# A decoder layer on eight cores: query products turned round, and six of the eight gate units in a row behind the near values

## The chip, the cores and the metric

One Trainium2 chip, eight cores, one launch. Each core computes 64 of the 512 tokens of the layer by itself; nothing is exchanged between cores. The metric is the device time of the slowest core in microseconds. Spans of the profile run from the first to the last instruction of one core.

## The reference

One layer, batch 1, 512 tokens, width 1024, all in float32:

```python
h = rms_norm(x, pre_mix_norm)
proj = h @ w_in                                    # 1024 x 8704
attn_cols, hg_cols, gate_cols = split(proj)        # 4608 | 2048 | 2048
y_attn = attention_branch(attn_cols, rel_bias)     # 3 groups, dilation 1, 4, 16, window 128, 512, 2048
y_hgrn = hgrn2_branch(hg_cols, lb, hgrn_norm)      # gated linear recurrence, 4 heads of 128, chunks of 32
gates = sigmoid(gate_cols).reshape(.., 2, 1024)
merged = gates[0] * (y_attn @ w_branch_attn) + gates[1] * (y_hgrn @ w_branch_hgrn)
x = x + rms_norm(merged @ w_out, post_mix_norm)
h = rms_norm(x, pre_ffn_norm)
x = x + rms_norm(conv_ffn(h), post_ffn_norm)       # up 1024 x 5632, causal conv of width 3, gelu gate, down 2816 x 1024
```

The three attention groups have 8 heads of 64 each; head slot j of the three groups is merged by softmax denominators, which is one softmax over all keys of the three groups.

## The kernel before

**Work of a core.** A core needs keys and recurrence inputs of its whole past (512 tokens, zero padded), but queries, gates and everything behind them only for its 64 tokens and two more ahead of them (`QN` = 66, the halo of the convolution).

**Units.** The weights are a stream of 75 units of 1 MB (128 partitions by 2048 float32). `UNITS` gives their order; PE handles one after the other, and ScalarE (ACT) and VectorE (DVE) run loops over the same list, each with its own reads behind each unit, strictly in that order. F and I (forget gate and values of the recurrence), HQ (its queries), K1, K2, K0 (keys of the groups), Q1, Q2, Q0 (queries), V0 (the near values of group 0), OG (output gate of the recurrence), each in two units; G (the merge gates) in eight; V1, V2 (values of the other groups) in two each; BH, BA (branch projections) two each; WO (output projection) four; U (up) 22 and D (down) 11. Before, the order is F I HQ K1 Q1 K2 Q2 K0 Q0 V0 OG G0..G7 V1 V2 BH BA .. WO U/D, and a down unit follows its up pair four pairs later (`DOWN_LAG`).

**Products.** Past units (F, I, K, V0) are float32 products made of three products in a faster format: weights and activations are split into a high and a low part. ACT makes the high part of a unit (`high_part`, L547, one copy of 128x2048 into one of the `w_hi` slots), DVE the low part (`low_part`, L722, raw minus high, in place), and PE runs `three` (L1033, products at L1036 to L1038). Query units (`query_unit`, L1180) do the same with the 66 activation columns stationary and 512 weight columns moving, or, for the units that `whole_weights` names, four float32 products on the unsplit weights (L1203). Their results have queries on partitions, so they are turned back by PE transposes (`turn`, L1244, L1246) for queries, OG, the merged branches, the norm and each up pair. Down units (`down_unit`, L1217) keep the 64 activation columns stationary (L1238 to L1241), and a folding product at the end (L1427) adds two partial sums. `values_unit` (L1141) is different: it weighs tokens (`weigh_tokens`, L1157) and then projects (`project`, L1166) with 64 weight columns stationary and 68 columns moving, heads by turns in the lower and upper half of the output partitions.

**Order around the change.** On DVE and ACT, `low_until(split_ahead(n))` and `high_until(...)` stand at the head of the loop body of unit n (before G0) and split two units ahead; behind them come the reads of unit n. Three `w_hi` slots (`BASE_HI`) and three extra ones later allow it. F0 and F1 have the longest work behind them on DVE: `forget` for two heads each (L774 to L782), the lines of the bias table behind F0, and the decayed keys behind F1 (L858 to L862). SyncE issues the weight loads in unit order (L469); the load of unit n waits until the unit that had its slot is done. Four base slots take turns; seven extra ones open when other tensors of the same memory are dead: `AFTER_OUT` (recurrence output done), `AFTER_SCORES`, `AFTER_PAST` (V0 done), `AFTER_PV` (V2 done), `AFTER_GATES`. GpSimd loads the three norm weights and the residual `x2` behind V2, and does the roots of the norms.

Of the kernel before, what the change touches and what calls it, by code (L numbers as in the profile page):

```python
# [38 lines left out]
HH = 4  # L39
# [87 lines left out]
TURN_BANK = {"HQ": 3, "Q1": 7, "Q2": 7, "Q0": 3, "OG": 3}  # L127


def reader(q):  # L130

    name = UNITS[FILLS[q][0]][0]
    return "act" if name[0] in "IVGU" or name in ("Q0", "Q1", "Q2") else "dve"
# [18 lines left out]
WHOLE = (("G", 1), ("G", 3), ("D", PAIRS - 1))  # L152


def whole_weights(n):

    name, i = UNITS[n]
    return name in VALUES + ("BA",) or name in ("WO", "U") and i % 2 == 1 or (name, i) in WHOLE


def split_count(n):

    return sum(not whole_weights(m) for m in range(n + 1))
# [21 lines left out]
HI, HI_BEFORE, _ = slot_plan(BASE_HI, EXTRA_HI, whole_weights)  # L185


QUARTERS = {AT["V1", 0]: AT["BH", 0], AT["V1", 1]: AT["BH", 1], AT["V2", 0]: AT["WO", 0], AT["V2", 1]: AT["WO", 2]}


def split_ahead(n):

    if n < AT["BH", 0]:
        return min(n + (2 if n < HI_AFTER_PAST - 2 else 3), AT["G", 7])
    if n < AT["WO", 3]:
        return AT["WO", 2] if n < AT["BH", 1] else AT["U", 0] if n < AT["WO", 2] else AT["U", 2]
    if n >= AT["U", 2 * PAIRS - 2] and n < AT["D", PAIRS - 1 - DOWN_LAG]:
        return AT["D", PAIRS - 2]
    return min(N_UNITS - 1, n + 5)
# [3 lines left out]
HQ_AFTER, STATE_AFTER, INTRA_AFTER, OUT_AFTER = AT["K1", 0], AT["K1", 1], AT["Q1", 0], AT["K2", 0]  # L203
ONORM_AFTER = AT["K2", 1]
# [34 lines left out]
def build(nc, A):  # L239
    ctx = ExitStack()  # L240
    with ctx:
# [131 lines left out]
        def per_query(b, n):  # L373
            return ps[:, b, 0:n * QN].rearrange("p (n t) -> p n t", n=n)
# [1157 lines left out]
```

## Time and profile before

| | us |
|---|---|
| median of 3 runs | 379.45 (377.38 to 398.45) |
| the profiled execution | 377.52 |
| its span, slowest core | 375.7 |
| spans of the eight cores | 372.7 to 375.7 |
| PE busy / DVE busy / ACT busy | 359.9 / 260.5 / 177.5 |
| loads from memory | 86.3 MB |

A row of the page names the line, the engine, what is written and read, the count, the busy time and the idle time ahead of it with what ended it. PE work shows as records; a float32 product makes two, a product of the split parts makes one. Records are pipelined, so the pace is the distance between their starts and not the length of one. The chain is followed back from the last instruction to whatever released each step.

### The profile page before, as it was taken

To read this page: it belongs to the slowest core of one execution; us is meant where nothing else is said; L and a number is where in the kernel's file an instruction comes from. 1 tells how busy PE (TensorE), PEld (TensorE's weight loads), DVE (VectorE), ACT (ScalarE), POOL (GpSimd) and SP (SyncE) were. 2 spreads that over 40 slices of the span, in tenths; PEclk is the share of its full clock that TensorE was granted. 3 is DMA by queue.
4 is the path that set the end of the run, shared out by engine and by line. 5 is a ranking of instruction groups with operands and counts; after the bars stand their busy time and mean duration, and the time that the engine had idled before them with its cause. 6 is when DMAs were issued, how large, how long until landed. Compare 5 with 4: busy or idle time off the path is not lost.

```text
span 375.7 us, 5490 instructions; the slowest of 8 cores (372.7 to 375.7 us)
## 1 busy us (share of the span) xinstructions
PE 359.9 (96%) x2132; PEld 246.1 (66%) x2132; DVE 260.5 (69%) x349; ACT 177.5 (47%) x215; POOL 18.2 (5%) x30
## 2 busy tenths in 40 slices
PE   6999999899999999999999999999999999999972
PEld 2678899688868878878655888544444455555530
DVE  3674999756189345987897466463757999989934
ACT  3872325452052226344983556223347576776411
POOL 0001056000000010000000000200000000000000
PEclk9999699999999899999999999999999999999988
DMA  6992308953332499799999934599999999998000
GB/s 157 264 326 95 113 4 204 248 194 113 112 133 92 140 302 338 276 297 323 306 325 347 343 145 177 178 271 350 335 347 338 340 352 331 348 345 322 1 0 28
DMA packets 14313, 86.95 MB, mean 231 GB/s; under 512 B 1880, under 2 KB 2008, under 8 KB 4816
## 3 DMA queue, kind: packets, MB, share of 16 engines
q1 hardware_dynamic: 13088, 83.56, 66.5%
q0 software_dynamic: 1056, 2.95, 3.9%
q8 instruction: 17, 0.28, 0.3%
q10 hardware_dynamic: 144, 0.10, 0.1%
q14 instruction: 8, 0.07, 0.1%
HBM read 86.31 MB, written 0.28 MB: 230 GB/s over the span
## 4 chain that ended last, share of the span: by engine, by line
PE 77%; DVE 13%; DMA 3%; ACT 2%; SPq 2%; issue 1%; DVEq 0%; ACTq 0%
PE ps L1036 15%; PE ps L1037 14%; PE ps L1038 14%; PE ps L1203 14%; PE ps L1157 5%; DVE w_lo L722 4%; DMA raw<-in_stream 3%; PE ps L1166 3%; PE ps L1239 2%; PE ps L1241 2%; SPq L478 1%; PE ps L1287 1%; PE ps L1246 1%; PE ps L1093 1%; DVE suffix L777 1%; PE ps L1226 1%
## 5 line engine op out<-in xcount | busy, mean ns | idle before, releaser
L722 DVE TENSOR_TENSOR w_lo<-raw,w_hi 128x2048 fp32r<-128x2048 f32 (+1 forms) x51 | 110.5, 2167 | 25.4 <-ACT w_hi L547 21.6
L547 ACT ACTIVATE w_hi<-raw 128x2048 fp32r<-128x2048 f32 x47 | 90.0, 1915 | 31.0 <-PE ps L1038 17.8
L1203 PE MATMUL ps<-raw,late_whole 128*66 128x512 f32 x120 | 53.8, 592 | 0.0
L1036 PE MATMUL ps<-w_hi,act_hi 128*66 128x512 f32 x116 | 48.5, 418 | 1.6 <-DVE w_lo L722 1.1
L1036 PE MATMUL ps<-xw_hi,w_hi 128*128 128x512 f32 (+1 forms) x128 | 48.0, 375 | 0.1
L1037 PE MATMUL ps<-xw_lo,w_hi 128*128 128x512 f32 (+1 forms) x128 | 46.9, 367 | 0.0
L1038 PE MATMUL ps<-xw_hi,w_lo 128*128 128x512 f32 (+1 forms) x128 | 46.8, 365 | 0.0
L1037 PE MATMUL ps<-w_lo,act_hi 128*66 128x512 f32 x116 | 45.6, 393 | 0.0
L1038 PE MATMUL ps<-w_hi,act_lo 128*66 128x512 f32 x116 | 45.5, 392 | 0.0
L1203 PEld LDWEIGHTS ps<-raw,late_whole 128*66 128x66 f32 x120 | 15.8, 138 | 27.2 <-issue 26.8
L1036 PE MATMUL ps<-w_hi,xw_hi 128*128 128x256 f32 (+1 forms) x96 | 28.3, 295 | 0.0
L1036 PEld LDWEIGHTS ps<-xw_hi,w_hi 128*128 128x128 f32 x128 | 24.5, 192 | 5.3 <-issue 0.7
L1038 PE MATMUL ps<-w_hi,xw_lo 128*128 128x256 f32 (+1 forms) x96 | 28.0, 292 | 0.0
L1037 PE MATMUL ps<-w_lo,xw_hi 128*128 128x256 f32 (+1 forms) x96 | 28.0, 292 | 0.0
L1038 PEld LDWEIGHTS ps<-xw_hi,w_lo 128*128 128x128 f32 x128 | 24.6, 192 | 4.0
L1037 PEld LDWEIGHTS ps<-xw_lo,w_hi 128*128 128x128 f32 x128 | 24.5, 192 | 3.9 <-issue 0.2
L1036 PEld LDWEIGHTS ps<-w_hi,act_hi 128*66 128x66 f32 x116 | 15.8, 137 | 13.0 <-issue 2.6
L1037 PEld LDWEIGHTS ps<-w_lo,act_hi 128*66 128x66 f32 x116 | 15.9, 137 | 10.8 <-issue 1.7
L1038 PEld LDWEIGHTS ps<-w_hi,act_lo 128*66 128x66 f32 x116 | 15.8, 136 | 10.9
L1239 PE MATMUL ps<-w_lo,a_hl 128*64 128x512 f32 x40 | 18.5, 470 | 2.5 <-DVE a_hl L1013 2.5
L1036 PEld LDWEIGHTS ps<-w_hi,xw_hi 128*128 128x128 f32 (+1 forms) x96 | 18.5, 193 | 0.8 <-issue 0.8
L1037 PEld LDWEIGHTS ps<-w_lo,xw_hi 128*128 128x128 f32 (+1 forms) x96 | 18.5, 193 | 0.0
(202 smaller groups left out, 485.1 us busy)
## 6 DMA issues: line engine op xcount, KB each, us to landing
raw<-in_stream SPq DMA_DIRECT2D x73, 1024.0 KB, 11.5
x_raw<-in_xT SPq DMA_DIRECT2D x8, 256.0 KB, 7.7
x_tok<-in_xt SPq DMA_DIRECT2D x1, 2048.0 KB, 17.8
raw<-in_stream SPq DMA_DIRECT2D x4, 256.0 KB, 7.8
raw<-in_stream SPq DMA_DIRECT2D x2, 512.0 KB, 12.1
table<-lines_scratch POOLq DMA_DIRECT2D x8, 128.0 KB, 9.3
table<-lines_scratch POOLq DMA_DIRECT2D x4, 194.0 KB, 8.1
con<-in_consts SPq DMA_DIRECT2D x1, 338.5 KB, 13.2
```

What stands on the lines that cost most here:

```text
L478: sp.dma_start(x_raw[:, k, :], A["xT"][:, k, :]).then_inc(x_landed[k], 16)
L547: tell(act.activation(w_hi[HI[n]][:, :], raw[SLOT[n]][:, :], ACT.Copy), hi_done)
L722: tell(dve.tensor_tensor(w_lo[SLOT[n]][:, cols], raw[SLOT[n]][:, cols], w_hi[HI[n]][:, cols].bitcast(F32), ALU.subtract), lo_done)
L777: run(dve.tensor_tensor_scan(suffix[:, 0:past], HF[:, h, past:0:-1], zero[:, :].to_broadcast([P, past]), 1.0, ALU.mult, ALU.add))
L1036: pe.matmul(dst, w[0], m[0], start=first and i == 0, stop=False)
L1037: pe.matmul(dst, w[0], m[1], start=False, stop=False)
L1038: ins = pe.matmul(dst, w[1], m[0], start=False, stop=last and i == len(pairs) - 1)
L1157: ins = pe.matmul(z_half(m, r // 2)[:, r % 2, :, :], x_tok[:, r, P * tile:P * (tile + 1)], PT12[:, g, :, r, :], start=True, stop=True)
L1166: ins = pe.matmul(head_values(h), raw[SLOT[n]][:, at + HD * h:at + HD * (h + 1)], z[m % 2][:, h, :, :], start=m == 0 and h < 2, stop=False ...
L1203: ins = pe.matmul(ps[0:QN, bank_of(*FILLS[q]), :], src[:, k, cols], raw[SLOT[n]][:, 512 * k:512 * k + 512], start=name == "BA" and k == 0, ...
L1239: ins = pe.matmul(ps[0:OWN, 6 + half, :], a[:, 0:OWN], lo, start=False, stop=False, skip_group_check=True)
L1241: ins = pe.matmul(ps[:, 6 + half, :], a, hi, start=False, stop=False, skip_group_check=True)
```

## The change

- **Query and down units are turned round.** Each is 32 float32 products per unit with 64 weight columns stationary and the 66 (down: 64) activation columns moving, in alternating halves of the output partitions. Results have features on partitions; the turns, the split activations (`act_hi`, `act_lo`, `yh_hi`, `a_hl` and others), `whole_weights` and the fold go. Only the past units are still split (`plain` names all others).
- **Norms and gates** work on the turned layout: sums of squares become PE products with ones, and per-token factors are spread over partitions by a product with a diagonal (`rs_diag`, `spread_norm`). The result is turned once at the end, and `x2` once at U5.
- **Order.** OG stands behind K2, ahead of Q2; G4 and G5 stand ahead of V0, the other six gate units in a row behind it; a down unit follows its pair two pairs later.
- **Splits.** Two `w_hi` slots in place of three. `SPLIT_AT` names the unit at whose head ACT and DVE split a later past unit: two units ahead, but never before the unit behind the one that last had the slot.
- **Slots of the stream.** Five base slots, thirteen extra ones.
- **Exponentials.** All eight heads at V0_0, where two heads per unit were done before; turns of probabilities behind V0_0, V0_1 and G6.
- **GpSimd** loads `x2` and one norm weight, in place of four tensors.

```diff
-UNITS = [(n, i) for n in ("F", "I", "HQ", "K1", "Q1", "K2", "Q2", "K0", "Q0", "V0", "OG") for i in range(2)]
-UNITS += [("G", i) for i in range(8)] + [(n, i) for n in VALUES for i in range(2)]
+UNITS = [(n, i) for n in ("F", "I", "HQ", "K1", "Q1", "K2", "OG", "Q2", "K0", "Q0") for i in range(2)]
+UNITS += [("G", 4), ("G", 5), ("V0", 0), ("V0", 1)] + [("G", i) for i in (6, 7, 0, 1, 2, 3)]
+UNITS += [(n, i) for n in VALUES for i in range(2)]
...
-DOWN_LAG = 4
+DOWN_LAG = 2
...
-BASE_SLOTS = 4
-AFTER_OUT, AFTER_SCORES, AFTER_PAST, AFTER_PV, AFTER_GATES = 14, 22, 27, 42, 47
-EXTRA_SLOTS = {AFTER_OUT: 4, AFTER_OUT + 1: 5, AFTER_PAST: 6, AFTER_SCORES: 7, AFTER_SCORES + 1: 8, AFTER_PV: 9, AFTER_GATES: 10}
+BASE_SLOTS = 5
+AFTER_OUT, AFTER_SCORES, AFTER_PAST, AFTER_PV = 16, 25, 32, 48
+EXTRA_SLOTS = {AFTER_OUT: 5, AFTER_OUT + 1: 6, AFTER_SCORES: 7, AFTER_SCORES + 1: 8}
+EXTRA_SLOTS.update({AFTER_PAST + i: 9 + i for i in range(6)})
+EXTRA_SLOTS.update({AFTER_PV + i: 15 + i for i in range(3)})
...
-BASE_HI = 3
-HI_AFTER_PAST, HI_AFTER_PV = 22, 44
-EXTRA_HI = {HI_AFTER_PAST: 3, HI_AFTER_PAST + 2: 4, HI_AFTER_PV: 5}
+HI_SLOTS = 2
+def plain(n):
+    return UNITS[n][0] not in PAST
...
+SPLIT_AT = {max(n - 2, HI_BEFORE[n] + 1): n for n in range(2, N_UNITS) if not plain(n)}
...
-EXP_AFTER = {AT["V0", 1] + i: (2 * i, 2 * i + 1) for i in range(HEADS // 2)}
-TRANSPOSE_AFTER = {AT["OG", 1] + pair: pair for pair in range(HEADS // 2)}
+EXP_AT = AT["V0", 0]
+TRANSPOSE_AFTER = {AT["V0", 0]: (0,), AT["V0", 1]: (1, 2), AT["G", 6]: (3,)}
...
-                if n < AT["G", 0]:
-                    low_until(split_ahead(n))
+                if n in SPLIT_AT:
+                    low_part(SPLIT_AT[n])
...
+                if n == YH_AFTER:
+                    dve.wait_ge(rstd_ready, 4)
+                    tell(dve.tensor_tensor(rs_diag[:, :, :], ident[0:QN, 0:QN].unsqueeze(1).to_broadcast([QN, HH, QN]),
+                                           rs[:, :].unsqueeze(2).to_broadcast([QN, HH, QN]), ALU.mult), o_diag)
+                    run(dve.tensor_tensor(sl[:, :, :], sl[:, :, :], o_raw[:, :, :], ALU.mult))
+                    dve.wait_ge(o_rows, 1)
+                    tell(dve.tensor_tensor(yh[:, :, :], sl[:, :, :], per_query(5, HH), ALU.mult), yh_ready)
...
-                three(ps[0:QN, bank_of(*FILLS[q]), :],
-                      [((hi[:, 4 * half + k, cols], lo[:, 4 * half + k, cols]), weights(n, 4, k, slice(0, 512))) for k in range(4)],
-                      first=half == 0, last=whole or half == 1).then_inc(unit_done, 1)
+                for k in range(4):
+                    for t in range(8):
+                        at = 512 * k + HD * t
+                        ins = pe.matmul(per_query(bank_of(*FILLS[q]), 4)[HD * (t % 2):HD * (t % 2) + HD, t // 2, :],
+                                        raw[SLOT[n]][:, at:at + HD], src[:, first + k, cols],
+                                        start=half == 0 and k == 0 and t < 2, stop=False, skip_group_check=True)
+                ins.then_inc(unit_done, 1)
...
             def down_unit(n, i):
...
+                pe.wait_ge(a_ready, 2 * i + 2)
                 for half in range(2):
                     for f in range(2):
...
+                        for t in range(8):
+                            at = 1024 * f + 512 * half + HD * t
+                            ins = pe.matmul(y_tiles(half)[HD * (t % 2):HD * (t % 2) + HD, t // 2, :], raw[SLOT[n]][:, at:at + HD],
+                                            a_raw[i % 3][:, f, :], start=i == 0 and f == 0 and t < 2, stop=False, skip_group_check=True)
```

## Rows read from the trace of the kernel before

**Rows 1.** The page: span, GB/s in 40 slices of 9.4 us, and the chain.
```profile
span 375.7 us, 5490 instructions; the slowest of 8 cores (372.7 to 375.7 us)
...
GB/s 157 264 326 95 113 4 204 248 194 113 112 133 92 140 302 338 276 297 323 306 325 347 343 145 177 178 271 350 335 347 338 340 352 331 348 345 322 1 0 28
...
PE 77%; DVE 13%; DMA 3%; ACT 2%; SPq 2%; issue 1%; DVEq 0%; ACTq 0%
```

**Rows 2.** Windows; last three columns: granted clock, DMA share, GB/s.
```profile
17.00:125.00 108.00, 106.81 (x627) 89.52 (x626) 74.92 (x90) 39.63 (x40) 13.09 (x17) 0.97 0.47 146
125.00:177.00 52.00, 51.21 (x452) 43.11 (x451) 34.96 (x35) 21.07 (x18) 1.04 (x1) 0.97 0.91 294
...
216.00:238.00 22.00, 21.83 (x319) 19.59 (x315) 14.63 (x25) 13.54 (x24) 0.00 (x0) 1.00 0.43 159
...
300.00:340.00 40.00, 40.00 (x158) 21.00 (x157) 36.88 (x50) 29.08 (x31) 0.00 (x0) 1.00 1.00 344
```

**Rows 3.** The chain in order of time, up and down units: start, length.
```profile
304.00 0.23 PE ps L1036
...
306.32 3.44 PE ps L1203 x8
...
314.63 3.44 PE ps L1203 x8
```

**Rows 4.** The chain, stage behind F0 and F1.
```profile
40.47 0.70 DVE HF L833
...
50.47 2.30 DVE w_lo L722
52.79 0.70 DVE HF L833
...
65.92 2.30 DVE w_lo L722
```

**Rows 5.** Instructions of line L1166: shortest, median, longest in ns.
```profile
L1166 PE MATMUL ps<-z,raw x256: 222/223/274, 210.9 to 237.6; 128*64 128x68 f32 x128
```

**Rows 6.** Timeline of PE in the value stage.
```profile
212.78 0.69 PE L1166 MATMUL ps<-z,raw 128*64 128x68 f32 x16
```

**Rows 7.** The chain: sums behind K2_1, scores of group 1, value stage.
```profile
137.24 0.42 PE ps L1394 x8
...
148.88 1.08 PE ps L1334 x64
...
210.98 0.63 PE ps L1166 x16
211.60 1.12 PE ps L1157 x8
```

**Rows 8.** The chain, the tail.
```profile
366.71 1.94 PE ps L1427 x4
...
372.12 0.75 DVE out_sb L1028
```

**Rows 9.** Windows: I0 and I1, recurrence output, one K0 unit, the value stage.
```profile
41.40:66.60 25.20, 25.20 (x193) 25.19 (x193) 23.64 (x42) 10.98 (x13) 11.55 (x15) 0.91 0.39 94
...
120.70:124.46 3.76, 3.76 (x38) 3.76 (x36) 1.67 (x3) 0.00 (x0) 0.00 (x0) 1.00 0.00 0
...
149.90:155.33 5.43, 5.43 (x52) 5.43 (x49) 5.16 (x9) 0.76 (x1) 0.00 (x0) 1.00 1.00 368
...
208.98:237.80 28.82, 28.59 (x418) 25.74 (x416) 18.55 (x32) 18.73 (x33) 0.00 (x0) 1.00 0.57 207
```

**Rows 10.** Timeline of DVE, the low part behind the state work.
```profile
107.31 2.29 DVE L722 TENSOR_TENSOR w_lo<-raw,w_hi 128x2048 fp32r<-128x2048 f32 x1
```

**Rows 11.** Loads issued from 122 to 125 us: count, KB, us to landing.
```profile
raw<-in_stream SPq DMA_DIRECT2D x1, 1024.0 KB, 7.2
```

**Rows 12.** Window over two heads' exponentials (line L610 alone).
```profile
180.10:181.66 1.56, 1.52 (x4) 1.00 0.97 373
```

**Rows 13.** Waits of the loads' queue, 216 to 239 us: total, times, longest.
```profile
SPq L469 <- PE ps L1166: 27.3, 4, 6.9
```

More of the change, by code:

```diff
@@ L232 @@
 _at = 0
-for _n, _w in (("ident", P), ("keys", KEYS), ("halo", 1), ("causal", CH), ("fold", QN)):
+for _n, _w in (("ident", P), ("keys", KEYS), ("halo", 1), ("causal", CH)):
     CON[_n] = (_at, _w)
@@ L350, in build @@
         o_raw = place("o_raw", [P, HH, QN])
-        yh_hi, yh_lo = [place(n, [P, HH, QN], F32R) for n in ("yh_hi", "yh_lo")]
         ya = place("ya", [P, HH, RES * QJ])
@@ L769, in _ @@
             tell(dve.tensor_copy(rstd_b[:, :], ps[:, 4, :]), rstd_b_ready)
+            run(dve.tensor_scalar(half_b[:, :], rstd_b[:, Q0:], 0.5, None, ALU.mult))
             def forget(h):
@@ L990, in _ @@
-                    dve.wait_ge(x2_sq, 1)
-                    root(ss[:, 2:3], var[0:QN, 0:1], DM)
-                    tell(dve.tensor_tensor(rs2[:, :], rs2[:, :], c("halo")[0:QN, :], ALU.mult), rs2_ready)
+                        tiles = slice(4 * half, 4 * half + 4)
+                        run(dve.tensor_tensor(w_out_pre[:, tiles, :], w_out_pre[:, tiles, :], bc(rows, 4), ALU.mult))
+                        tell(dve.tensor_tensor(h2[:, tiles, :], w_out_pre[:, tiles, :], x_pre[:, tiles, :], ALU.add), h2_ready)
@@ new lines, in _ @@
+                    run(dve.tensor_tensor(w_out[:, :, :], w_out[:, :, :], bc(rows, KC), ALU.mult))
+                    tell(dve.tensor_tensor(x2[:, :, :], w_out[:, :, :], x2[:, :, :], ALU.add), x2_ready)
+                if n == NORM2_SUMS:
+                    dve.wait_ge(norm_sums, 2)
+                    root(ps[0:QN, 4, 0:1], DM)
+                    dve.wait_ge(rstd_ready, roots[0])
+                    tell(dve.tensor_scalar(rs_diag[:, 0, :], ident[0:QN, 0:QN], rs[:, 0:1], c("halo")[0:QN, :], ALU.mult, ALU.mult), norm_diag)
@@ new lines, in down_unit, with sum_squares @@
+                    if i == PAIRS - 1:
+                        ins.then_inc(half_done, 1)
+                if i < PAIRS - 1:
+                    ins.then_inc(unit_done, 1)
+            def sum_squares(bank, squares, tiles, first=True, last=True):
+                rows = squares.shape[2]
+                for t in tiles:
+                    ins = pe.matmul(ps[0:rows, bank, 0:2], squares[:, t, :], ones[:, 0:2], start=first and t == tiles[0],
+                                    stop=last and t == tiles[-1])
+                return ins
@@ L1266, in transpose_keys, with spread_norm @@
+            def spread_norm(count):
+                pe.wait_ge(norm_diag, count)
+                pe.matmul(ps[:, 5, 0:QN], ones[0:QN, :], rs_diag[:, 0, :], start=True, stop=True).then_inc(norm_rows, 1)
             def transpose_keys(t):
@@ new lines, in _ @@
+                if n == AT["WO", 3]:
+                    pe.wait_ge(wo_sq, 1)
+                    sum_squares(4, x_sq2, range(4), last=False)
+                    pe.wait_ge(wo_sq, 2)
+                    sum_squares(4, x_sq2, range(4, 8), first=False).then_inc(norm_sums, 1)
+                    keep_warm(1, 3)
+                    spread_norm(1)
+                if n == NORM2_SUMS:
+                    pe.wait_ge(x2_sq, 1)
+                    sum_squares(4, x_sq2, range(8)).then_inc(norm_sums, 1)
@@ new lines, in _ @@
+                if n == NORM2_ROWS:
+                    spread_norm(2)
+                if n == X2_TURN:
+                    for t in range(KC):
+                        ins = pe.transpose(ps[0:OWN, 3 + t // 4, P * (t % 4):P * (t % 4) + P], x2[:, t, HALO:], ident)
+                    ins.then_inc(x2_turned, 1)
+            squares = y_sq[:, :, :, :].rearrange("p f n t -> p (f n) t")
+            pe.wait_ge(x2_kept, 1)
+            for half in range(2):
+                pe.wait_ge(y_kept, half + 1)
+                for t in range(4):
+                    ins = pe.transpose(ps[0:OWN, 4 + half, P * t:P * t + P], y[:, half, t, :], ident)
+                ins.then_inc(y_turned, 1)
+                pe.wait_ge(y_squared, half + 1)
+                ins = sum_squares(3, squares, range(4 * half, 4 * half + 4), first=half == 0, last=half == 1)
```

562 lines of the change are left out of this document (180 added, 382 removed).

## The prediction

> **What bounds the kernel now.** I read the page first: the span is 375.7 us, all eight cores lie within 3 us of it, and the chain that ended last lies on TensorE (PE) for 77% and on VectorE (DVE) for 13%; the GB/s of the slices show loads that trickle in the first third, run full, have a hole, and run full to their end [rows 1]. The windows put numbers to that: DMA share 0.47 from 17 to 125 us, 0.91 from 125 to 177 us, 0.43 from 216 to 238 us, and 1.00 at 344 GB/s from 300 to 340 us, with PE busy for all of those 40 us [rows 2]. So the late kernel has two bounds that nearly touch. A weight unit is 1,024 KB, 1.049 MB: 3.05 us at 344 GB/s. Two up units and a down unit take PE 314.63 - 306.32 = 8.31 us [rows 3], their loads 9.15 us. PE lives on a stock of landed units and has used it up at the end: the last load lands at about 348 us (the slices after the 37th, of 9.4 us each, move almost nothing [rows 1]); the last down units and the closing norm follow.
>
> The early kernel is bound by DVE. The chain from 40 to 68 us is one DVE queue: the work behind unit F0, the low part of a unit's weights (2.30 us), the work behind F1, and another low part, on which PE waits [rows 4].
>
> **The change, part by part.** (1) *The narrow product.* Before, a query unit is 12 products of 66 stationary activation columns by 512 moving weight columns on split weights, 0.23 us each, 2.8 us; or 8 records on whole weights, 3.44 us of the chain [rows 3]. After, it is 32 products, 64 weight columns stationary and 66 activation columns moving, in alternating halves of the output partitions, all on whole weights. The kernel before has this very form at L1166 (64 stationary, 68 moving, float32, halves by turns): 128 products, 256 records of 0.22 us [rows 5]. Sixteen records last 0.69 us [rows 6], so their starts are (0.69 - 0.22) / 15 = 31 ns apart; a group costs the chain 0.63 us [rows 7], with its entry and exit paid each time. Hence a unit of 64 records costs 64 x 31 ns = 2.0 us in a row, and 4 x 0.63 = 2.5 us at worst. I take 2.0, since after the change 64 records follow each other with nothing between. The lower end, 66 columns for 68, is 1.9.
>
> Can PE be fed at that pace? 64 records of L1334 take 1.08 us, 17 ns each [rows 7]. The Trainium skill ("TensorE: Matmul & The Clock Gate", "Wait — 56ns, not 53.3ns?") says that without hardware decoding the sequencer spends about 62 ns per MATMUL; were each record one, a unit would be 64 x 62 ns, an estimate of 4.0 us. The trace disagrees, with 17 ns.
>
> 59 units take this form (48 query units, 11 down units). Gone as well: the high and low parts of 31 query and 10 down units, twenty groups of four turns on PE, and the fold (1.94 us [rows 8]).
>
> (2) *Two high-part slots in place of three.* The high part of I0 now waits for F0, and its low part stands in DVE's queue behind F0's work, not ahead of it; I1's stands behind F1's. `rstd_b` is ready 2.3 us before the first row of [rows 4], at 38.1, and `half_b` adds 0.2; F0's work takes 50.47 - 40.47 = 10.0 us, to 48.3; low part of I0 to 50.6; F1's work 65.92 - 52.79 = 13.1, to 63.7; low part of I1 to 66.0. PE, free at 41.4, waits 9 us for I0, and then to 66.0 for I1. Both took 25.2 us before [rows 9], so I1 needs 12.6, to 78.6, and four key turns take 0.5: HQ0 starts at 79.1, not at 68.3 (65.92 + 2.30), 10.8 us later. Its own low part is gone, which is in this sum. The two HQ units and their turn give back 1.5 us; K1 and the state products stay. Q1 gives back nothing, since K2_0 still waits for its low part behind the state work on DVE (107.31 + 2.29 = 109.60, PE at 109.7 [rows 10]). So K2_0 starts 9.3 us later, and the recurrence output, which ended at 124.46 [rows 9], ends at 133.5 (Q1's turn, 0.25, is gone ahead of it).
>
> (3) *The loads.* Load 14 was issued when that output ended and landed 7.2 us later [rows 11]; now it is load 16, at 140.7. From there the ring has five base slots and thirteen extra ones, and I follow it load by load with PE. K2_1 ends 9.1 us later than before, where the norm's sums behind it end at 137.66 [rows 7]: 146.6. OG and Q2_0, three units, end at 152.6. Then PE waits for `rs_diag`: DVE has it behind OG's silu (to 152.1) and the low part of K0_0, whose high part comes after OG's tanh on ScalarE (to 153.5): low part to 155.8, `rs_diag` 156.3, spreading product 156.9. Queued behind that wait is Q2_1; it ends at 158.9, 4.3 us late. Two K0 units of 5.43 [rows 9] and the scores between (1.1) end at 171.0. The load of G6 waits for that and lands at 177.2.
>
> The second stall: the last scores are read by 184.6, then DVE does V0_1's low part and G5's product, to 187.8, and only now come the eight exponentials in one block, 0.78 us each (1.56 for two [rows 12]). V0_0 ends at 187.4, its turn of probabilities waits for two of them, to 190.1: 2.7 us. The values start where the old stretch puts them: 209.0 [rows 9] - 137.5 = 71.5 us, less 12 x 0.8 + 2 x 1.4 = 12.4 for fourteen narrow units, less 1.8 for three turns and an old wait, plus 4.3 + 2.7: 64.3, so 210.9, and they end 28.8 us later, at about 240.
>
> After G6's load 50 remain. The old hole came from four waits for value units, 27.3 us [rows 13]; now six slots open behind V0_1 (196.7) and the gates' slots are free, so only load 32 is late, by 1.0. 177.2 + 50 x 3.05 + 1.0 = 330.7; two GpSimd loads of 264 KB add 1.5: the last unit lands at 332.2.
>
> (4) *PE against that.* From 240: eight units to the output projection (16 us), the norm (now sums over partitions and one spreading product; 5 taken, an estimate), 33 units (66), 1 for turning `x2`: 328. PE waits for loads at the end, with 4 us in hand, which also cover the norm's stall. DVE has 3.4 us of convolution and gating per 9.15 us of loads, for a down unit two pairs back: hidden; if it were late it would cost those 3.4 us once.
>
> (5) *Tail.* The last down unit, 2.0, to 334.2. Copy and square of the second half (0.45 each), sums and variance (0.4), GpSimd's root (1.1, an estimate: two operations hid it before), two last operations of 0.75, and 375.7 - 372.87 = 2.8 us from the last one's end to the end of the span [rows 8]: 7.1, span 341.3.
>
> **Sum.** 341.3 against the profiled 375.7. That execution took 377.5 in all, 1.8 beyond its span, and the median of the runs is 1.9 above it: 341.3 + 1.8 + 1.9 = 345.
>
> **Rivals.** *A, the forecast: loads are the bound, 345 us* [rows 2, 6].
>
> *B: PE stays the bound.* If each 16 records cost 0.63, a unit costs 2.5. Eighteen units before the values add 7 us (values end at 247), then 41 x 2.5 + 6 = 108.5, to 355.5; tail and offsets 10.8: 366 us. For it: only groups of sixteen exist before; against it: the 31 ns inside them. From 2.15 us on the time rises by some 55 us per us of a unit.
>
> *C, the other side: narrow products lose their pace over a long row.* In the value stage 24 records share 1.12 + 0.63 us [rows 7], 73 ns each; if its bursts only spend what was queued during the wide products, a unit costs 64 x 73 ns = 4.7 us and the kernel 366 + 2.2 x 55 = 487. It decides from 2.75 us per unit, 43 ns per record (level with before), and shows over 2% from 2.9. Against it: 17 ns over 64 records [rows 7], and clock 1.00 through the value stage [rows 9]. By the skill's 62 ns it would be an estimate of some 450 us, against the same row.
>
> *D: the early order costs more.* The 9 us of idle PE ahead of I0 let the granted clock drop, which was 0.91 there already [rows 9]. I0 has 15.4 us for its 12.6, so 2.8 are free; but each further stall before 171 us moves all loads after it one for one: 5 to 8 us, 350 to 353.
>
> **How the numbers follow.** A 0.58 (about 345), D 0.12 (to 353), B 0.15 (355 to 375), C 0.15. A, D and 0.11 of B are faster by over 2%; 0.04 of B and 0.02 of C lie within; 0.13 of C are slower. A's own range is 338 (units at 1.9, loads at 350 GB/s, half the stall at `rs_diag`) to 352. For 8 in 10: 338 to 368, which leaves out C and the top of B. A measurement of this kernel tells about 2% from no change: faster 0.81, same 0.06, slower 0.13.
>
> **What would show it.** Right: units of 64 records near 2.0 us; PE idle for 9 us ahead of I0; DMA share near 1 from 140 to 332 us without a hole; PE waiting for `raw` after 300 us. Wrong: PE busy without gaps through the up stage (B), records 43 ns or more apart (C), or a hole in the loads between 177 and 330 us, where a slot or a queued wait comes later than I followed it.

## The result and the profile after

The changed kernel takes 384.94 us (median of 4, 383.95 to 397.28), the kernel before beside it 378.41 us: a ratio of 1.0175, 95% interval 1.0114 to 1.0235. In the run of 397.28 us two cores had a lower granted clock than in the others, and the ratio leaves such runs of both kernels out. The change makes the kernel slower by some 1.8%, where 345 us and faster was predicted, and the range (338 to 368) does not hold it; whether the loss passes 2% the interval leaves open. The profiled execution has a span of 383.4 us.

The page of the kernel after: span, engines, the 40 slices (9.6 us each), and in the list of DMA queues the one that brings instructions.

```profile
span 383.4 us, 11505 instructions; the slowest of 8 cores (374.5 to 383.4 us)
...
PE 320.3 (84%) x5290; PEld 290.3 (76%) x5290; DVE 164.2 (43%) x300; ACT 78.1 (20%) x127; POOL 18.0 (5%) x28
...
PEclk9999669899999989699899999996987989889999
...
GB/s 170 282 313 167 110 36 173 97 156 177 109 111 199 45 268 313 348 234 168 311 356 261 323 330 338 339 335 315 346 338 345 338 330 333 306 289 5 3 5 30
...
q8 instruction: 42, 0.69, 0.7%
...
PE 70%; DVE 11%; issue 9%; DMA 3%; SPq 3%; ACT 2%; POOL 0%; DVEq 0%; ACTq 0%
```

PE is still most of the chain [rows 1], but its busy time fell from 359.9 to 320.3 us and the span did not follow. DVE fell from 260.5 to 164.2 us. The hole in the loads that the kernel before had there is gone: from the 23rd slice to the 36th (211 to 345 us) they run full. New is "issue", 9% of the chain: time in which PE waited for no semaphore that the profile shows. PE's waits name the place (us in total, times, longest):

```profile
PE ps L1087 <- issue: 27.5, 14, 3.3
PE ps L920 <- DVE w_lo L636: 14.8, 4, 10.1
PE ps L1100 <- issue: 4.2, 2, 2.8
PE ps L983 <- DVE qpad L641: 3.3, 1, 3.3
PE ps L1246 <- DVE rs_diag L804: 2.0, 1, 2.0
PE ps L1047 <- issue: 1.6, 1, 1.6
```

L1087 is the narrow product of query units, L1100 that of down units, L1047 the projection of the values. Together they have 33.3 us of issue waits in 17 places (an eighteenth, 0.5 us, lies in the norm). In windows (columns as in [rows 2]):

```profile
251.00:300.00 49.00, 37.09 (x850) 35.01 (x849) 12.74 (x32) 1.43 (x3) 2.54 (x4) 0.83 1.00 336
300.00:344.00 44.00, 30.08 (x803) 29.08 (x799) 16.40 (x43) 6.67 (x15) 0.00 (x0) 0.89 0.96 325
344.00:383.00 39.00, 33.23 (x1070) 32.52 (x1068) 19.49 (x47) 4.28 (x12) 0.54 (x1) 0.98 0.04 11
```

While the loads are full PE handles 803 matmul records in 44 us, with the granted clock at 0.83 to 0.89. When they have ended (last unit landed at 344.5) it handles 1,070 in 39 us at 0.98. The timeline of PE shows what lies between: start, length, line, count of records, and the idle time ahead.

```profile
256.19 0.63 PE L1087 MATMUL ps<-yh,raw 128*64 128x66 f32 x15
260.16 2.91 PE L1087 MATMUL ps<-yh,raw 128*64 128x66 f32 x48 [3.34 <-issue]
262.86 3.43 PE L1087 MATMUL ps<-ya,raw 128*64 128x66 f32 x64
266.12 0.63 PE L1087 MATMUL ps<-merged,raw 128*64 128x66 f32 x15
268.16 3.95 PE L1087 MATMUL ps<-merged,raw 128*64 128x66 f32 x127 [1.41 <-issue]
274.91 0.28 PE L1087 MATMUL ps<-merged,raw 128*64 128x66 f32 x2 [2.79 <-issue]
```

(The last row is cut by the end of the window.) Every 127 matmul records (48 + 64 + 15, then 127), which with their weight loads are 254 instructions, PE stands still. With PE's own waits counted it is 256: in all fourteen traces, on all eight cores, PE has 1,371 issue waits, and every one lies at the same place of a period of 256 instructions. The kernel before has none. A fed run of 127 lasts 3.95 us, 31 ns a record, exactly the pace of [rows 6]; behind the 3.34 us gap it is 2.91 / 48 = 61 ns and 3.43 / 64 = 54 ns for a while, since the granted clock had fallen to its lower level (1.2 GHz) at 259.0 us, in the gap. Between 250 and 344 us the clock is at that level in seven stretches; six of them begin in an issue wait or within 1.5 us behind one.

The transfers of the instruction queue itself, 16 KB each, start at these times in the loaded stretch and behind it (ordinary list, from the trace's DMA records):

```
loads full : 302.85  310.61  317.55  324.63  330.88  337.70        mean distance 6.97 us
loads ended: 345.51  349.84  353.65  357.07  360.93  364.86  368.20 mean distance 3.78 us
```

So a piece of 16 KB is 256 instructions; PE uses one up in some 4 us and gets one each 7 us while the loads are full. The traces also show where the 7 us go. The waits mark the instruction with which each piece begins, so the time at which PE enters a piece can be read off. From 285 us to the last load, 57 pieces on the eight cores, the transfer of the next piece starts 4.4 us after PE has entered the one before it (median; 2.9 to 5.4), lasts 0.93 us, and PE goes on 1.4 us after its end. When the loads have ended it starts 0.6 us after (median; 0.03 to 2.5) and lasts 1.03 us. One piece is fetched ahead and no more, and what the loads lengthen is the time before its transfer, not the transfer.

Theory I, made of this: **PE is bound by the supply of its own instructions, which shares the DMA engines with the weight loads.** Rivals: the narrow products are slow in themselves over a long row, or the clock is what costs (theory II in the expectations below); or PE stalls by a fixed time at each boundary of a piece (theory L).

### The profile page after: what moved, and what is told of

The parts are those of the page before. It is cut to its first block, busy times and chain, and to the rows that moved or that the text cites. A ratio compares the mean times of both kernels' runs of the same rounds, so it can differ in the third digit from the quotient of the medians.

```text
span 383.4 us, 11505 instructions; the slowest of 8 cores (374.5 to 383.4 us)
## 1 busy us (share of the span) xinstructions
PE 320.3 (84%) x5290; PEld 290.3 (76%) x5290; DVE 164.2 (43%) x300; ACT 78.1 (20%) x127; POOL 18.0 (5%) x28
## 4 chain that ended last, share of the span: by engine, by line
PE 70%; DVE 11%; issue 9%; DMA 3%; SPq 3%; ACT 2%; POOL 0%; DVEq 0%; ACTq 0%
PE ps L1087 26%; PE ps L920 8%; PE ps L921 8%; PE ps L922 8%; PE ps L1100 6%; PE ps L1038 4%; DVE w_lo L636 3%; DMA raw<-in_stream 3%; PE ps L1047 3%; SPq L454 2%; PE ps L1141 1%; DVE suffix L689 1%; ACT w_hi L515 1%; PE ps L1203 1%; PE ps L1111 1%
## 5 line engine op out<-in xcount | busy, mean ns | idle before, releaser
L1087 PE MATMUL ps<-h,raw 128*64 128x66 f32 x1408 | 51.7, 240 | 12.1 <-issue 10.9
L1087 PEld LDWEIGHTS ps<-h,raw 128*64 128x64 f32 x1408 | 49.9, 155 | 13.0 <-issue 12.8
L1087 PE MATMUL ps<-xq,raw 128*64 128x66 f32 x1152 | 40.4, 233 | 8.2 <-issue 8.2
L1087 PEld LDWEIGHTS ps<-xq,raw 128*64 128x64 f32 x1152 | 38.2, 147 | 10.8 <-issue 10.6
L636 DVE TENSOR_TENSOR w_lo<-raw,w_hi 128x2048 fp32r<-128x2048 f32 x10 | 22.9, 2293 | 19.4 <-ACT w_hi L515 19.2
L1100 PE MATMUL ps<-a_raw,raw 128*64 128x64 f32 x704 | 24.1, 228 | 5.0 <-issue 4.2
L1100 PEld LDWEIGHTS ps<-a_raw,raw 128*64 128x64 f32 x704 | 23.0, 144 | 5.5 <-issue 5.5
L515 ACT ACTIVATE w_hi<-raw 128x2048 fp32r<-128x2048 f32 x10 | 19.1, 1914 | 16.6 <-PE ps L922 16.3
L735 DVE TENSOR_TENSOR K<-ps,rstd_b 128x512 f32<-128x512 f32 x8 | 8.5, 1068 | 31.2 <-PE ps L922 31.2
L922 PEld LDWEIGHTS ps<-w_hi,xw_lo 128*128 128x128 f32 (+1 forms) x96 | 18.8, 196 | 0.0
```

Of the source, the lines that this page charges most:

```text
L515: tell(act.activation(w_hi[HI[n]][:, :], raw[SLOT[n]][:, :], ACT.Copy), hi_done)
L636: tell(dve.tensor_tensor(w_lo[SLOT[n]][:, :], raw[SLOT[n]][:, :], w_hi[HI[n]][:, :].bitcast(F32), ALU.subtract), lo_done)
L735: tell(dve.tensor_tensor(K12[int(name[1]) - 1][:, 2 * i + j, :, :], residues(ps[:, b, :]), residues(rstd_b[:, :]), ALU.mult), fill_read["d ...
L922: ins = pe.matmul(dst, w[1], m[0], start=False, stop=last and i == len(pairs) - 1)
L1087: ins = pe.matmul(per_query(bank_of(*FILLS[q]), 4)[HD * (t % 2):HD * (t % 2) + HD, t // 2, :], raw[SLOT[n]][:, at:at + HD], src[:, first + ...
L1100: ins = pe.matmul(y_tiles(half)[HD * (t % 2):HD * (t % 2) + HD, t // 2, :], raw[SLOT[n]][:, at:at + HD], a_raw[i % 3][:, f, :], start=i == ...
```

## The experiments

**1. Light loads.** From BH0 on each load brings a quarter of its unit, and the products read that quarter again; the output from there on is not that of the reference.

```diff
-                sp.dma_start(raw[s][:, :], A["stream"][n, :, :]).then_inc(landed[s], 16)
+                cols = slice(0, 512) if n >= AT["BH", 0] else slice(0, 2048)
+                sp.dma_start(raw[s][:, cols], A["stream"][n, :, cols]).then_inc(landed[s], 16)
```

> The changed kernel, but from the first branch-projection unit on each load brings only the first 512 of the 2048 columns of its unit, and every product of these units reads those columns (so branch projections, output projection, up and down products are not those of the reference). Instructions of TensorE (PE) are the same in number, order and form; only the load traffic of the last 41 units falls to a quarter. Theory I (instruction supply): PE's idle time there, 27.5 us in 14 waits put down to issue with the longest 3.3 us, is PE waiting for its own instructions, which come in pieces of 16 KB through the same DMA engines as the weights, late when these are full. Then the issue waits after 250 us vanish, a unit takes 2.0 us throughout, and the span is about 251 + 41 x 2.0 + 6 + 8 = 347 us. Theory II (clock or product): the narrow products themselves let PE fall back, loads have no part in it: issue waits and span stay, about 383 us. Theory III (only the early DVE order): same as II.

Measured: 354.99 us in one run, span 353.2 us where 347 was expected. Its issue waits:

```profile
PE ps L1088 <- issue: 17.0, 7, 3.4
```

Two of its windows:

```profile
255.00:262.00 7.00, 5.64 (x194) 5.50 (x189) 2.99 (x7) 0.00 (x0) 0.00 (x0) 1.00 1.01 244
...
310.00:340.00 30.00, 29.95 (x1022) 29.81 (x1019) 16.52 (x43) 3.51 (x10) 0.00 (x0) 1.00 0.07 20
```

PE has the same instructions and runs 1,022 matmul records in 30 us without a gap. Five of the seven waits are those up to 221 us, where the loads are whole; the sixth, 3.13 us at 260.6, lies in a window in which other transfers filled the DMA engines once more (share 1.01); the last is 0.64 us at 303.6. These two make 3.8 of the 6 us above the expectation. So long rows of narrow products are not slow, and boundaries cost nothing, if the DMA engines have room.

**2. Half the products.** Whole loads, but from BH0 on four of the eight tiles of each narrow unit are computed; the rest of their output is left out.

```diff
-                    for t in range(8):
+                    for t in range(4 if n >= AT["BH", 0] else 8):
```

> The changed kernel with whole loads, but from the unit BH0 on each narrow unit does four of its eight tiles of products (the other tiles of its output are left out), so 64 instructions' records for 1 MB of loads and not 128. Theory I, rate: pieces of instructions come no faster than one in 7 us while the loads are full, and three units (192 records) now need one piece in 9.15 us of loads: issue waits behind BH0 vanish, the loads bound the kernel, last load near 182.5 + 50 x 3.05 = 335, time 343 to 352 us. Theory L, a fixed stall of 2 to 3 us at every boundary of 254 records: about 9 waits of that length remain in the stream, though hidden partly in waits for loads. Theory M, the loss was not of instructions but of the clock or of a slower record: record pace stays above 40 ns per record and the time is still bound by loads.

Measured: 358.54 us in one run. The waits now end on loads, with issue waits left behind BH0 only up to 307 us, while PE still works off its stock of units:

```profile
PE ps L1087 <- issue: 20.6, 9, 4.0
...
PE ps L1087 <- DMA raw<-in_stream: 7.4, 6, 2.0
PE ps L1100 <- DMA raw<-in_stream: 7.2, 6, 2.0
```

A window of the same kernel, once the loads pace PE:

```profile
320.00:340.00 20.00, 13.10 (x216) 11.94 (x216) 7.21 (x19) 1.39 (x4) 0.00 (x0) 0.50 0.99 341
```

Half the instructions under the same loads brought nearly what a quarter of the loads under the same instructions had brought. The time alone proves little, since half the products are also half of PE's own work; what speaks for theory I is where the waits lie. I had expected no issue wait behind BH0 at all; as long as PE has landed units in stock it still asks for a piece sooner than one comes, and only where the loads pace it (from 310 us) do the waits end. The last load landed at 345.3, not 335, and PE, half idle, runs at clock 0.50 to the end: the 6.5 us above the expected range.

**3. Half the instructions by 128 stationary columns.** The same arithmetic in 16 products per unit in place of 32, in query and down units alike.

```diff
-                    for t in range(8):
-                        at = 512 * k + HD * t
-                        ins = pe.matmul(per_query(bank_of(*FILLS[q]), 4)[HD * (t % 2):HD * (t % 2) + HD, t // 2, :],
-                                        raw[SLOT[n]][:, at:at + HD], src[:, first + k, cols],
+                    for t in range(4):
+                        at = 512 * k + P * t
+                        ins = pe.matmul(per_query(bank_of(*FILLS[q]), 4)[:, t, :],
+                                        raw[SLOT[n]][:, at:at + P], src[:, first + k, cols],
```

> The changed kernel, with 16 products of 128 stationary weight columns per query or down unit where there are 32 of 64 columns by halves: half the PE instructions per unit (64 where there were 128), the same results. PE's own time per unit rises: the records of the token weighing, 128 stationary columns, are 116 ns apart for 136 moving columns, and a load of 128 columns bounds 66 moving ones from below, so 32 records cost 3.4 to 3.7 us where 64 cost 2.0. Theory I: 256 instructions then last 13 us, no piece is late, issue waits vanish, and the unit comes to about what 2.0 us and its share of the waits came to in the loaded stretch (3.65 us): span 375 to 392. Theory II: the waits stay and the dearer products come on top: 59 x 1.5 us, some 60 us or more slower.

Measured: 541.5 us. In the profiled execution three of the eight cores took some 85 us longer than the others at a mean clock of 0.75 (in the other five, three to eight of them); on core 0 the granted clock fell at 302.5 us and stayed at its lower level to the end. So I read core 3, with a span of 448.8 us and a clock of 0.91. It has no issue wait. But a row of its timeline, in a window with clock 1.00, shows 64 records in 7.31 us, 114 ns each:

```profile
380.60 7.31 PE L1087 MATMUL ps<-h,raw 128*128 128x66 f32 x64
```

A window of the same core:

```profile
300.00:340.00 40.00, 40.00 (x197) 40.00 (x196) 8.67 (x22) 3.33 (x6) 0.55 (x1) 0.50 0.57 202
```

A unit of 32 such records costs 3.66 us for the 2.0 us of 64 narrow ones. And from 300 to 340 us the clock was at its lower level though PE was busy for all 40 us. The waits vanish as theory I says. Its time does not come: 375 to 392 us was expected, and the 65 us that core 3 lies above the changed kernel's span are about what theory II had named. The units explain them: 59 at 1.66 us more each are 98 us, against 33 us of waits saved. So this run decides by its waits and not by its time, and the form is too dear to gain by it.

**4. Part (2) undone.** The high part of I0 is made early, in a third slot laid over memory that is used later.

```diff
-HI, HI_BEFORE, _ = slot_plan(HI_SLOTS, {}, plain)
+HI, HI_BEFORE, _ = slot_plan(HI_SLOTS, {}, lambda n: plain(n) or n == 2)
+HI[2] = HI_SLOTS
...
+        w_hi.append(place("w_hi2", [P, 2048], F32R, gate_at))
```

> The changed kernel, with the high part of I0 in a third slot (memory of gate, sl, th, yh and rs_diag, not in use until HQ) and its split at the head of F0, ahead of DVE's work behind F0; I1's at the head of F1 as before. It undoes part (2) of the change alone. PE's wait for w_lo ahead of I0 (10.1 us) goes and HQ0 starts about 11 us earlier, as in the kernel before. Theory I and II: that moves everything behind it, the loads as well, and the span falls by 8 to 11 us, to 373 to 375. If the loads were the bound behind 170 us and did not start earlier, 0 to 3 us.

Measured: 377.31 us, 0.989 of the kernel before (0.9827 to 0.9953); 373 to 375 was expected. Two slots in place of three thus cost 7.6 us by the two medians, and some 11 us by the two ratios to the kernel before (1.0175 and 0.989, each with that kernel beside it); the prediction had HQ0 10.8 us later. The other parts of the change together give a gain of 1%. The waits for the supply remain:

```profile
PE ps L1092 <- issue: 34.3, 15, 4.1
PE ps L1105 <- issue: 5.3, 2, 3.7
...
PE ps L1116 <- issue: 2.4, 1, 2.4
```

**5. Fewer loads in flight.** Each load waits until the last but one has landed.

```diff
+                if n >= 18:
+                    sp.wait_ge(landed[SLOT[n - 2]], 16 * SLOT_USE[n - 2])
```

> The changed kernel, with one more wait in the loads' queue: from unit 18 on, load n is issued only when load n-2 has landed, so that at most two are in flight (four and more before; a load took 12.1 us to land in the median). Theory I in the form that the piece of instructions stands behind what is already queued: the queue is shorter, pieces come sooner, waits of 2.9 us shrink to 1 us or less, and the span falls by 8 to 15 us, if two loads in flight still fill the engines (landing 6.1 us or less). Theory I in the form that the piece only gets its share of full engines: waits stay, span within 3 us. Theory II: within 3 us, or slower where the engines are not filled.

Measured: 391.91 us, 1.0287 of the kernel before (1.0224 to 1.035) and 7 us above the changed kernel, where one form of theory I had 8 to 15 us less and the other no change; the engines are no longer filled. The issue waits are no shorter:

```profile
PE ps L1089 <- issue: 35.9, 17, 4.6
```

A window, with DMA share 0.85:

```profile
300.00:344.00 44.00, 28.82 (x863) 27.58 (x864) 14.38 (x38) 4.31 (x11) 0.00 (x0) 0.96 0.85 286
```

The transfer of a piece starts 4.3 us after PE has entered the one before (median behind 285 us), as it did with the full queue (4.4). The length of the queue of loads is not what delays a piece, as long as two are always in flight.

**6. Smaller descriptors.** Each load is issued as four of 512 columns, so that a contiguous run of it (a descriptor) is 2 KB and not 8 KB, in the changed kernel, in that of experiment 4, and in the kernel before as the control.

```diff
-                sp.dma_start(raw[s][:, :], A["stream"][n, :, :]).then_inc(landed[s], 16)
+                for c in range(4):
+                    cols = slice(512 * c, 512 * c + 512)
+                    sp.dma_start(raw[s][:, cols], A["stream"][n, :, cols]).then_inc(landed[s], 16)
```

> The changed kernel with each weight load issued as four loads of 512 columns, so that a descriptor moves 2 KB and not 8 KB; the same bytes, nothing left out. In the changed kernel's unit stream under full loads TensorE's instructions came in pieces of 16 KB about 7.0 us apart (302.85 to 337.70, five intervals), each good for some 254 records, which TensorE finishes in about 4 us. Theory J, a piece's transfer waits its turn behind whole descriptors of the loads: with a quarter of the size the pieces come 2 to 4 us apart, the issue waits (33 us on PE in the changed kernel) fall below 10 us and the time to 350 to 362 us. Theory K, the piece waits for bandwidth whatever the descriptors: issue waits stay near 33 us and the time at 383 to 392 us (2 KB descriptors move somewhat less per us: 127 GB/s at a share of 0.40 in the run with light loads, 317 at full share against 337).

> The same 2 KB descriptors with the high part of I0 made early, in a third slot, as in the run that undid part (2) (377.3 us). Theory J: issue waits below 10 us, time 342 to 354 us, faster than both kernels. Theory K: 376 to 384 us.

> The kernel before with the same 2 KB descriptors, as the control of what they cost by themselves. It had no issue waits behind full loads, so neither theory gives a gain. If 317 GB/s holds in place of 344, its last 50 loads take 3.3 us each instead of 3.05: up to 12 us more, 380 to 392 us; if the loads keep their rate, 377 to 381 us.

Measured: 394.19 us (1.041 of before, 1.029 to 1.0531), 385.52 us (1.0138, 1.0052 to 1.0224) and 395.02 us (1.0397, 1.0338 to 1.0456). Theory J is out and the waits stayed, as theory K says: the pieces came no closer (299.31, 305.91, 311.86, 319.17, 326.03, 332.58, 340.06 us: 6.8 us apart), their transfers still start 4.3 us after PE has entered the piece before (median), and a transfer still lasts 0.93 us. So it is not the transfer itself that lacks bandwidth. All three times lie 1.5 to 3 us above the ranges expected (383 to 392, 376 to 384, 380 to 392), and the loads got slower than I had taken, 310 GB/s in the kernel before where it had 344 [rows 2] and 317 was taken. The issue waits of the changed kernel with 2 KB descriptors:

```profile
PE ps L1096 <- issue: 31.7, 16, 4.2
```

A window of the kernel before with them:

```profile
300.00:340.00 40.00, 40.00 (x156) 19.88 (x155) 36.28 (x52) 28.07 (x34) 0.00 (x0) 1.00 1.00 310
```

**7. The supply by itself.** Two rows of 256 tiny products, behind U9 and behind D8.

```diff
+                if n in (AT["U", 9], AT["D", 8]):
+                    for _ in range(256):
+                        pe.matmul(ps[0:HD, 5, 0:2], ones[:, 0:HD], ones[:, 0:2], start=True, stop=True)
```

> The changed kernel with two rows of 256 tiny products added (64 stationary columns of ones, 2 moving ones, into a bank that is free): one behind the up unit U9, while the loads are full, one behind the down unit D8, when they have ended; the outputs stay the same. Each row is about 1,024 records, four pieces of instructions. Theory I: under full loads the pieces come 7.0 us apart, so the first row takes about 28 us, most of it issue waits; without loads they come as fast as PE wants them, at 3.7 us or less, and the second row takes under 16 us. Theory L, a fixed wait at a boundary: both rows take the same pace of records plus 2 to 3 us for each of four boundaries, in the second row none only if the wait needs full loads. If both rows take the same time, the loads have nothing to do with the supply.

Measured: 491.79 us in one run, and inconclusive on the supply. The two rows took some 53 us each, where 28 and under 16 us were expected. The first in the timeline:

```profile
329.44 52.77 PE L1232 MATMUL ps<-ones 128*64 128x2 f32 x509
```

A window within each:

```profile
333.00:385.00 52.00, 52.00 (x518) 52.00 (x519) 0.57 (x2) 0.29 (x1) 0.00 (x0) 0.50 0.04 14
430.00:480.00 50.00, 50.00 (x510) 50.00 (x511) 0.00 (x0) 0.00 (x0) 0.00 (x0) 0.50 0.01 1
```

At 104 ns a record PE wants a piece each 13 us, and the loads had stopped for want of free slots (share 0.04), so neither row stood under full loads. What it shows: products of two columns, issued without a gap, let the clock fall to 0.50.

**8. Fewer instructions, spread over the loads.** On the kernel of experiment 4, the second unit of up pairs 1 to 6 takes the old wide form on whole weights; its result is copied by ScalarE and added, turned, to the first unit's by four products.

```diff
+                if n in WIDE:
+                    pe.wait_ge(conv_done, 1)
+                    for k in range(4):
+                        ins = pe.matmul(ps[0:QN, 5, :], src[:, first + k, cols], raw[SLOT[n]][:, 512 * k:512 * k + 512],
+                                        start=k == 0, stop=k == 3)
...
+                if n - 1 in WIDE:
+                    u = WIDE[n - 1]
+                    pe.wait_ge(wide_copied, u)
+                    for t in range(4):
+                        ins = pe.matmul(per_query(bank_of(n - 1), 4)[:, t, :], u_tok[:, P * t:P * t + P], ident[0:QN, 0:QN],
+                                        start=False, stop=False, skip_group_check=True)
```

> The kernel with I0's high part made early (377.3 us), and in six of the up pairs (1 to 6) the second unit in the wide form on whole weights: 66 activation columns stationary, 512 weight columns moving, four products (3.44 us in the kernel before), a copy by ScalarE and four products that add its turned tiles to the first unit's. Three units then take PE 2.0 + 3.44 + 2.0 and about 1.0 for the turning, 8.4 us, with some 290 records where 384 stood. Theory I, pieces of 254 records come 7.0 us apart under full loads whatever PE does: 290 records are 8.0 us of supply, under PE's 8.4, so issue waits all but vanish in this stretch, three units take 8.4 to 9 us where they took 10.95, and the time falls by about 8 us to 366 to 372 us. Theory L, a fixed wait of 2 to 3 us at each boundary: three units take 8.4 + 2.6 = 11.0 us, no gain, 376 to 381 us.

Measured: 378.7 us, 0.9598 of the kernel before (0.9499 to 0.9698), which itself took 394.4 us on this chip and 378 to 381 on the others. So this ratio flatters the change; by its own time it gains nothing on the 377.3 us of experiment 4. PE waited 3.2 us for the convolution of pair 0 ahead of the first wide product. Without that wait (the first wide product in another bank), on another chip, with experiment 4's kernel beside it:

> The kernel with six wide up units (378.7 us against 394.4 of the kernel before on its chip, 0.960), with the first wide product in another bank, so that it no longer waits for the convolution of pair 0 (3.2 us of PE idle at 288, and a slow 5.3 us product behind it). Theory I: the supply of instructions is no bound in this stretch, so the 3.2 us come back, less what it pays as stall elsewhere: some 3 us below that kernel, a ratio to before of 0.945 to 0.965. If the pieces of instructions still bound the stretch, an earlier product gains nothing: 0.96 to 0.97.

> The kernel with I0's high part made early, all narrow (0.989 of before on another chip), beside the kernel with wide up units on the same chip. Theory I: in the stretch from the gate-branch units to the end of the loads its three units take about 11 us against about 9, over some five triples, so it is 8 to 11 us slower than the kernel with wide units. Theory L (a fixed wait at each boundary of instructions): the same time as that kernel within 3 us.

Measured: 373.61 us, 0.9875 (0.9842 to 0.9909; 0.945 to 0.965 was expected), and 376.37 us, 0.9934 (0.9913 to 0.9954); the kernel before 378.95. The timeline of the kernel with wide units, a pair and the next one's first unit:

```profile
310.46 2.09 PE L1110 MATMUL ps<-h,raw 128*64 128x66 f32 x64
312.48 3.65 PE L1103 MATMUL ps<-raw,h 128*66 128x512 f32 x8
316.06 2.08 PE L1123 MATMUL ps<-a_raw,raw 128*64 128x64 f32 x64
318.07 1.11 PE L1257 MATMUL ps<-con,u_tok 66*128 66x66 f32 x8
319.11 2.09 PE L1110 MATMUL ps<-h,raw 128*64 128x66 f32 x64
```

Its window from 294 to 334 us, and then that of the all-narrow kernel:

```profile
294.00:334.00 40.00, 40.00 (x619) 26.35 (x619) 15.63 (x40) 7.50 (x17) 0.00 (x0) 1.00 1.00 337
```

```profile
294.00:334.00 40.00, 28.83 (x756) 27.72 (x757) 13.07 (x34) 4.63 (x12) 0.00 (x0) 0.87 0.97 334
```

Three units take 319.11 - 310.46 = 8.65 us, as expected (8.4), under loads at share 1.00. PE is busy for all 40 us at clock 1.00, and from 278 us on it has no issue wait, where the all-narrow kernel stands still in eight places between 286 and 336 us, six of them 1.4 to 3.6 us long, and has the clock at 0.87. A piece now lasts 8.1 us (median), so that the next one is there in time, though its transfer still starts 3.1 us after PE has entered the piece (median). Six boundaries from 291 to 332 us pass without a wait with the loads running. A fixed stall at boundaries (theory L) is out.

The gain in time, though, is 2.8 us and not 8 to 11. The two kernels can be laid side by side from the first wide unit to the last turning: this stretch takes 49.1 to 49.2 us on every one of the eight cores with wide units, and 47.8 to 55.3 us, 52.5 in the mean, with narrow ones. That is 3.3 us, about the gain. I had taken 10.95 us for three narrow units; with narrow units the stretch has 2,080 instructions, 16.25 units, which is 9.7 us for three, and on seven cores its last 3.6 to 4.7 us lie behind the last load, where the narrow form has no waits. This is the fastest version here, 1.2% under the kernel before beside it; experiment 4's is under it by 0.7%.

## Why the prediction was wrong

**(1) The narrow product.** Its size was right: 64 records in a row take 2.04 to 2.09 us, for 2.0 predicted, and 31 ns was the pace even in rows of 127. The step that failed is the next one, "Can PE be fed at that pace? 64 records of L1334 take 1.08 us, 17 ns". That row shows that instructions which are already there are issued at 17 ns. It says nothing of how fast new ones arrive, since 64 records and their weight loads are half of one 16 KB piece. One boundary does fall into that row, at 149.5 us, but the piece ahead of it had lasted 10.8 us, long enough for the next. The number that I should have set against it is the count: the kernel before has 17 pieces on PE's queue, the changed one 42, and 59 units of 128 instructions ask for 30 of them, one each 4 us where the row is unbroken.

```profile
q8 instruction: 17, 0.28, 0.3%
```

(The page of the kernel before.) The Trainium skill ("Runtime: NRT & Kernel Launch", "Instruction fetch mechanics") says that an engine's instructions are refilled in 16 KiB blocks of 256 over a DMA queue of its own, and that the cost of crossing a boundary is mostly hidden. The size and the count agree with the 42 pieces here; the cost does not while loads fill the DMA engines: 17 waits, 33.3 us, up to 3.3 us each. The 62 ns per MATMUL that the prediction weighed would have given 4.0 us per unit, not far from the 3.6 us measured under load, but the mechanism is another: within a fed run it is 31 ns, and with light loads 1,022 records in 30 us are 29 ns each. So the step that failed is the feeding of PE, a term that stood at nothing in the sum: 7 us a piece under full loads where the narrow form needs one each 4 us.

**(2) Two slots.** Right in place, and near in size: PE idle for 10.1 us ahead of I0 (9), I1 at 66.5 (66.0), HQ0 at 80.1 (79.1), K2_0 at 120.9 (119.0), the recurrence output's end at 135.6 (133.5). Undone, it gives back 7.6 us or more (experiment 4).

**(3) The loads.** Load 16 landed at 142.5 (140.7), and the stall at `rs_diag` came. G6 landed at 182.5 (177.2), the values started at 221.6 (210.9) and ended at 251.3 (240): of these 11.3 us, 9.7 are issue waits of PE, six of them between 154 and 244 us (1.74, 0.91, 2.04, 0.95, 2.53 and 1.56), the rest is what (2) had been short by. The hole was gone as forecast. The last unit landed at 344.5 (332.2): 5.3 us came from G6's start, and 50 loads at 3.24 us in place of 3.05 with their extras made the other 7.

**(4) PE against that.** The step "PE waits for loads at the end, with 4 us in hand" turned round. From the end of the values to the end of the last down unit PE took 375.7 - 251.3 = 124.4 us where the prediction had 94.2. The difference is 30 us, or 36 us against PE's own sum of 88 us, to which the 94.2 add the wait for loads. Two terms that stood in no sum make 33 of them: 23.5 us of issue waits (11 places), and records at the lower clock: 1,590 record distances within the narrow rows between 251.5 and 345 us took 59.4 us, 37.4 ns each, 10 us more than at 31 ns. Beyond 345 us they take 29 ns. So PE had some 16 units left when the last load landed, and that landing bounded nothing; the loads cost time only through the instructions that they held up.

**(5) The tail.** 383.4 - 375.7 = 7.7 us (7.1; its terms as they are written add up to 6.7).

**The rivals.** C (narrow products lose their pace over a long row, 0.15) was the right side and the nearest: a row is fed for 127 records, then starves. Its reason, bursts that spend what was queued, is what happens, but its price did not hold: a unit costs 3.6 us only while the loads are full and 1.87 behind them, so that 385 us came out and not 487. B was wrong, records did not take 0.63 us per 16. D showed, and near its size (it gave 5 to 8 us): G6's load landed 5.3 us late, 1.7 of them by an issue wait. Alone it would have given 350 to 353 us. What I did not have is a resource that both bounds share: I set PE and the loads side by side as if they were independent, while PE's instructions came over the same DMA engines.

What stays open: what holds back the start of a piece's transfer under full loads, 4.4 us in place of 0.6. It is neither the number of loads queued (down to two) nor the size of their descriptors, and the transfer itself is no slower. Light loads also took traffic off the memory, so that a queue at the DMA engines is the likely reason and not a shown one; one load in flight, or loads kept off the engine that brings the instructions, was not tried.

## What to carry to other kernels

Count instructions as well as engine time: before cutting a product into many short ones, divide the number of PE instructions, weight loads included, by 256 and set the pieces against 7 us each wherever weights stream at full rate (4 us were no bound with light loads). It is the time of each single piece that counts, as only one is fetched ahead. A form with fewer, longer instructions in the loaded stretch removes the waits (8.65 us for three units without one), but its own cost took most of the gain: 2.8 us were left. And a gap can cost twice, as the clock that falls in it slows what follows: here some 10 us of slower records beside 23.5 us of waits.

## What the runs showed of the hardware

- PE's instructions arrive in 16 KB transfers of 256 instructions on a queue of their own: about 7.0 us apart under full loads when PE starves, 3.8 us apart behind them, with no wait.
- The transfer of the next piece starts behind PE's entry into the one before it, by 4.4 us under full loads and 0.6 us without, and lasts 0.93 and 1.03 us (medians of the changed kernel).
- Loads issued as four with descriptors of 2 KB, in place of one with 8 KB, went from 344 to 310 GB/s, and the kernel before took 4.0% longer.
- Float32 products with 128 stationary and 66 moving columns follow each other at 114 ns a record at full clock, against 31 ns with 64 stationary columns in alternating halves of the output: 3.66 us against 2.0 us for the same work.
- The clock can be at its lower level with PE busy without a gap: 0.50 over 40 us of the 128-column form, and 0.50 over 50 us of two-column products.
